# Router of a mixture of experts: the first quad's one-hot from place and expert number, row parts and gathers in another order, a later wait for zeroed operands

### What is the reference?

```python
x = layer_norm(DN_ALPHA * h + mixed, ln1_g[l], ln1_b[l])
g_logits = (xt @ w_group + b_group).astype(f32)
grp = jnp.argmax(g_logits, axis=-1)
...
top_v, top_i = lax.top_k(e_in_grp, TOP_K)
weights = (jax.nn.softmax(top_v, axis=-1) * p_grp).reshape(n_asg)
expert = (grp[:, None] * EXPERTS_PER_GROUP + top_i).reshape(n_asg)
...
gate, up = jnp.split(xb @ w_gate_up[e], 2, axis=-1)
return (jax.nn.silu(gate) * up) @ w_down[e]
...
x = layer_norm(DN_ALPHA * x + ffn, ln2_g[l], ln2_b[l])
```

### Which lines change?

The counts leave the first quad's path: its one-hot is made from the expert number and the place alone (a row is expert times 64 plus place; places of 64 and more get a large number, and so fall outside). The full destinations follow later, for the other quads. TensorE does the places first and the counts after; ScalarE copies the counts. One low part is made ahead of the one-hot and three behind it; the gathers take high parts ahead of low parts. The wait for zeroed operands moves from before the first expert to its combine. Part of the layer norm's statistics is taken ahead of the last tile's product.

```diff
--- before.py
+++ after.py
@@ -289,11 +289,12 @@
         r_, at_ = {}, 64
         for name, n in (("lg", 72), ("gl", 8), ("gt", 8), ("g1", 8), ("ge", 8), ("em", 64), ("tmp", 64), ("tmp2", 64), ("o1", 64),
                         ("o2", 64), ("gtop", 2), ("top1", 2), ("top2", 2), ("place", 2), ("ev", 2), ("pg", 2),
-                        ("w1", 2), ("w2", 2), ("dest", 4), ("cnt", 32), ("nb", 32), ("end", 32), ("beg", 32),
+                        ("w1", 2), ("w2", 2), ("dest", 4), ("first", 4), ("over", 64), ("cnt", 32), ("nb", 32), ("end", 32), ("beg", 32),
                         ("eb", MAXB - NE), ("e64", 32), ("cmp", (MAXB - NE) * 32)):
             r_[name] = m_r[:, at_:at_ + n]
             at_ += n
         assert at_ <= NP_COLS, at_
+        FAR = float(2 * MAXB * SLOTS)
         m_P = x_lo[:, 512:512 + 2 * QUAD]
         m_xT = moe_room(KT * QUAD)
         m_PW = moe_room(8 * P)
@@ -341,6 +342,7 @@
             sem(n) for n in ("ln1_out", "ln1_in", "ln1_cols", "stats_made", "ln_std", "x_scale", "x2_gained", "x2_ready"))
         route_in, route_exp, m_ready, table_ready = (
             sem(n) for n in ("route_in", "route_exp", "m_ready", "table_ready"))
+        late_turned = sem("late_turned")
         rows_lo, g_full, g_made = sem("rows_lo"), sem("g_full"), sem("g_made")
         p_made, pw_made, pw_turned, parts_made, moved = (
             sem(n) for n in ("p_made", "pw_made", "pw_turned", "parts_made", "moved"))
@@ -1060,6 +1062,8 @@
                     x = turn(ps[x_tiles[p][0]][:, m % 4 * P:(m % 4 + 1) * P], xs)
                     if m % 4 == 3:
                         x.then_inc(full[x_tiles[p][0]], 1)
+                    if m == 6:
+                        x.then_inc(late_turned, 1)
                 for p in range(2):
                     xs = h[:, m * TA + p * P:m * TA + (p + 1) * P]
                     r = mm(ps[t_route[0]][:, p * 64:p * 64 + 36], xs, w_route[:, m * 36:(m + 1) * 36],
@@ -1074,10 +1078,11 @@
 
             for j in range(4):
                 project(u0 + j, T, 2 * j, X, SEQ, x_base=None if j else 88,
-                        between=(lambda: tokens_2(2)) if j == 3 else None)
+                        between=(lambda: tokens_2(2)) if j == 3 else None,
+                        within=(lambda: tokens(6)) if j == 3 else None)
                 if 1 <= j < 3:
                     tokens_2(j - 1)
-            tokens_2(3)
+            tokens(7)
 
 
             pe.wait_ge(y_ready, 1)
@@ -1089,39 +1094,39 @@
             for _ in range(4):
                 mm(ps[0][:, :], m_zero, cst[:, 0:512], False, False)
             pe.wait_ge(m_ready, 1)
+            M0, both = m_r[:, 0:32], m_r[:, 0:64]
+            t = plan["pos"].at(0)
+            bank = free(t)
+            experts = C("iota", 0, 32, slice(0, 1)).rearrange("p (a n) -> p a n", a=1).to_broadcast([1, 2, 32])
+            for at in (0, 64):
+                mm(bank[:, at:at + 64], C("upper"), both, True, False)
+                m = mm(bank[:, at + 32:at + 64], C("ones"), M0, False, at == 0)
+            mm(bank[:, 64:128].rearrange("p (a n) -> p a n", a=2), C("iota", SLOTS, SLOTS + 1, slice(0, 1)).to_broadcast([1, P]),
+               experts, False, True).then_inc(full[t[0]], 1)
             t = plan["cnt"].at(0)
             bank = free(t)
-            M0, M1 = m_r[:, 0:32], m_r[:, 32:64]
             mm(bank[:, 0:32], C("ones"), M0, True, False)
-            mm(bank[:, 0:32], C("ones"), M1, False, True).then_inc(full[t[0]], 1)
-            t = plan["pos"].at(0)
-            bank = free(t)
-            mm(bank[:, 0:32], C("upper"), M0, True, True)
-            mm(bank[:, 32:64], C("upper"), M1, True, False)
-            mm(bank[:, 32:64], C("ones"), M0, False, True)
-            for p, left in enumerate(((("upper", M0),), (("upper", M1), ("ones", M0)))):
-                at = slice(64 + 32 * p, 96 + 32 * p)
-                for i, (name, M) in enumerate(left):
-                    mm(bank[:, at], C(name), M, i == 0, False)
-                m = mm(bank[:, at], C("iota", SLOTS, SLOTS + 1, slice(0, 1)).to_broadcast([1, P]), C("iota", 0, 32, slice(0, 1)),
-                       False, True)
-            m.then_inc(full[t[0]], 1)
+            mm(bank[:, 0:32], C("ones"), m_r[:, 32:64], False, True).then_inc(full[t[0]], 1)
 
             for _ in range(3):
                 mm(ps[0][:, :], m_zero, cst[:, 0:512], False, False)
 
-            def gather(q, n):
+            def gather(q, n, parts=(0, 1)):
 
                 bank = ps[GATHER[q]]
-                if q == 3:
+                if q == 3 and 0 in parts:
                     pe.wait_ge(g_made, 4 * n + 1)
-                for j in range(2):
-                    kt = 2 * q + j
+                for low in parts:
+                    x = (m_xhi, m_xlo)[low]
                     for p in range(2):
-                        for x in (m_xhi, m_xlo):
+                        if low and len(parts) == 1:
+                            pe.wait_ge(rows_lo, 2 * (q // 2) + p + 1)
+                        for j in range(2):
+                            kt = 2 * q + j
                             m = mm(bank[:, j * QUAD:(j + 1) * QUAD], x[p][:, kt * P:(kt + 1) * P],
-                                   m_P[:, p * QUAD:(p + 1) * QUAD], p == 0 and x is m_xhi, p == 1 and x is m_xlo)
-                m.then_inc(g_full, 1)
+                                   m_P[:, p * QUAD:(p + 1) * QUAD], low == p == j == 0, low == 1 and p == 1)
+                if 1 in parts:
+                    m.then_inc(g_full, 1)
 
             def combine(s, ps_of=(0, 1), ys=m_y):
 
@@ -1167,6 +1172,8 @@
                 for p in range(2):
                     m = turn(ps[7][:, p * P:(p + 1) * P], m_PW[:, (2 * s + p) * P:(2 * s + p + 1) * P])
                 m.then_inc(pw_turned, 1)
+                if s == 0:
+                    pe.wait_ge(y_ready, 2)
                 combine(s - 1, (0,))
 
                 pe.wait_ge(evac[5], E_BASE[5] + b + 1)
@@ -1201,10 +1208,14 @@
             pe.wait_ge(p_made, 1)
             for i in (4, 5, 6):
                 pe.wait_ge(evac[i], E_BASE[i])
-            for q in range(4):
-                pe.wait_ge(rows_lo, 2 if q < 2 else 4)
-                gather(q, 0)
-            pe.wait_ge(y_ready, 2)
+            gather(0, 0, (0,))
+            gather(1, 0, (0,))
+            gather(0, 0, (1,))
+            gather(1, 0, (1,))
+            gather(2, 0, (0,))
+            gather(2, 0, (1,))
+            gather(3, 0, (0,))
+            gather(3, 0, (1,))
             def quads(first, end):
 
                 with pe.Fori(first, end) as quad:
@@ -1573,6 +1584,8 @@
             nc.scalar.activation(r_["ge"], r_["ge"], ACT.Exp).then_inc(route_exp, 1)
             act.wait_ge(route_in, 2)
             nc.scalar.activation(r_["ev"], r_["ev"], ACT.Exp).then_inc(route_exp, 1)
+            t = plan["cnt"].at(0)
+            nc.scalar.activation(r_["cnt"], filled(t)[:, 0:32], ACT.Copy).then_inc(evac[t[0]], 1)
 
 
             def gathered(q, n):
@@ -2235,26 +2248,34 @@
             own()
             for i in range(KT):
                 to_x(i, tile(zg, i, SEQ), SEQ)
+
+            def stats_of(p, part, n=1):
+                at = (LN_STATS, 288)[p] + 6 * part
+                return small[:, at:at + 6 * n]
+
             did(v.tensor_scalar(m_alpha, C("ident"), ALPHA, None, ALU.mult))
             v.memset(m_zero, 0.0).then_inc(y_ready, 1)
             for i in range(QUAD // P):
                 did(v.tensor_scalar(m_iota[:, i * P:(i + 1) * P], C("iota"), float(i * P), None, ALU.add))
-            did(v.tensor_scalar(r_["e64"], C("iota", 0, 32), 1.0, float(SLOTS), ALU.add, ALU.mult))
+            did(v.tensor_scalar(r_["e64"], C("iota", 0, 32), float(SLOTS), FAR + SLOTS, ALU.mult, ALU.add))
             did(v.tensor_copy(meta_i[0:1, 0:NE], C("iota", 0, NE, slice(0, 1))))
             for i in range(KT):
                 split_to(plan["wo"][0] + i // 2 + 1)
                 if i == 6:
                     for p in range(2):
-                        v.bn_stats(small[:, LN_STATS + 12 * p:LN_STATS + 12 * p + 6], filled(plan["xtok"].at(2 * p))[:, :])
+                        v.bn_stats(stats_of(p, 0), filled(plan["xtok"].at(2 * p))[:, :])
+                if i == 7:
+                    dve.wait_ge(late_turned, 2)
+                    for p in range(2):
+                        v.bn_stats(stats_of(p, 1), ps[plan["xtok"].at(2 * p + 1)[0]][:, 0:384])
                 t = plan["wo"][1].at(i)
                 v.scalar_tensor_tensor(tile(h, i, SEQ), tile(h, i, SEQ), ALPHA, filled(t)[:, 0:SEQ], ALU.mult, ALU.add)\
                     .then_inc(evac[t[0]], 1)
             for p in range(2):
-                last = v.bn_stats(small[:, LN_STATS + 12 * p + 6:LN_STATS + 12 * p + 12],
-                                  filled(plan["xtok"].at(2 * p + 1))[:, :])
-            then(last)
+                last = did(v.bn_stats(stats_of(p, 2), filled(plan["xtok"].at(2 * p + 1))[:, 384:512]))
+            own()
```

(91 more changed lines are left out.)

### Where does the old version spend its time?

One profiled execution on the slowest core, in us unless ns is written; L12 is line 12 of the kernel. 1 busy time (PEld: TensorE's weight loads), 2 busy tenths in 40 slices (PEclk: granted clock), 3 DMA queues, 4 the chain that ended last, 5 costly groups with the idle time before them and its releaser, 6 DMA issues.

```text
span 1804.4 us, 31906 instructions
## 1 busy us (share of the span) xinstructions
PE 1752.5 (97%) x12556; PEld 1418.9 (79%) x12556; DVE 1077.5 (60%) x1919; ACT 705.9 (39%) x1119; POOL 21.2 (1%) x26
## 2 busy tenths in 40 slices
PE   9999999999999999999999999998999999999996
PEld 8999989799999999998899998997953333333332
DVE  6775565787665877669787756868772222222223
ACT  5434453463444534455644446855321101110110
POOL 0000000000000000000000001000020000000000
PEclk9999999999999999999999999998999999999998
DMA  6445333444553355531245545442769999999996
GB/s 235 181 168 199 128 136 146 63 149 173 177 201 135 140 186 195 196 141 53 94 181 180 208 176 187 141 164 94 326 251 397 429 427 428 427 427 429 427 428 259
DMA packets 42339, 409.71 MB, mean 227 GB/s; under 512 B 5304, under 2 KB 5304, under 8 KB 7056
## 3 DMA queue, kind: packets, MB, share of 16 engines
q1 hardware_dynamic: 40032, 402.21, 57.1%
q0 software_dynamic: 1936, 5.79, 1.6%
q10 hardware_dynamic: 288, 0.52, 0.1%
HBM read 405.87 MB, written 2.63 MB: 226 GB/s over the span
## 4 chain that ended last, share of the span: by engine, by line
PE 84%; DVE 10%; DMA 4%; ACT 1%; issue 1%; DVEq 0%; SPq 0%; ACTq 0%
PE ps L598 82%; DMA soon<-w_gate_up 4%; PE ps L602 2%; DVE w_lo L1655 1%; DVE h L1761 1%; DVE x_lo L1717 1%; DVE h L1765 1%; DVE rs L1697 1%; DVE arena L2028 1%; DVE arena L2056 0%; DVE small L2034 0%; DVE small L2033 0%; DVE arena L2185 0%; DMA raw<-w_units 0%; DVE zg L1725 0%
## 5 line engine op out<-in xcount | busy, mean ns | idle before, releaser
L598 PE MATMUL ps<-x_hi,w_hi 128*128 128x256 f32 (+1 forms) x2144 | 617.0, 288 | 13.1 <-DVE x_lo L1715 5.0
L598 PE MATMUL ps<-x_lo,w_hi 128*128 128x256 f32 (+1 forms) x2144 | 610.8, 285 | 0.0
L598 PE MATMUL ps<-x_hi,w_lo 128*128 128x256 f32 (+1 forms) x2144 | 609.2, 284 | 0.0
L1655 DVE TENSOR_TENSOR w_lo<-raw,w_hi 128x1024 fp32r<-128x1024 f32 (+1 forms) x352 | 441.1, 1292 | 76.8 <-ACT w_hi L1257 76.6
L598 PEld LDWEIGHTS ps<-x_hi,w_hi 128*128 128x128 f32 x2144 | 403.9, 188 | 24.8 <-issue 9.2
L1257 ACT ACTIVATE w_hi<-raw 128x1024 fp32r<-128x1024 f32 (+1 forms) x352 | 379.7, 1112 | 107.9 <-PE ps L598 83.2
L598 PEld LDWEIGHTS ps<-x_hi,w_lo 128*128 128x128 f32 x2144 | 405.9, 189 | 0.0
L598 PEld LDWEIGHTS ps<-x_lo,w_hi 128*128 128x128 f32 x2144 | 404.9, 189 | 0.2
L598 PE MATMUL ps<-hid_hi,w_hi 128*128 128x272 f32 (+1 forms) x720 | 206.0, 286 | 0.7 <-DVE hid_lo L1717 0.3
L598 PE MATMUL ps<-hid_hi,w_lo 128*128 128x272 f32 (+1 forms) x720 | 204.6, 284 | 0.0
L598 PE MATMUL ps<-hid_lo,w_hi 128*128 128x272 f32 (+1 forms) x720 | 204.0, 283 | 0.0
(11 more groups left out here) (329 smaller groups left out, 1973.2 us busy)
## 6 DMA issues: line engine op xcount, KB each, us to landing
raw<-w_units SPq DMA_DIRECT2D x144, 1024.0 KB, 4.8
soon<-w_gate_up SPq DMA_DIRECT2D x34, 2048.0 KB, 18.2
late<-w_gate_up SPq DMA_DIRECT2D x30, 2048.0 KB, 18.3
raw<-w_out_units SPq DMA_DIRECT2D x32, 1408.0 KB, 6.0
soon<-w_down SPq DMA_DIRECT2D x16, 2048.0 KB, 18.6
late<-w_down SPq DMA_DIRECT2D x16, 2048.0 KB, 18.4
bias_rows<-kT POOLq DMA_DIRECT2D x1, 1536.0 KB, 33.4
cst<-table SPq DMA_DIRECT2D x1, 1448.0 KB, 11.9
```

Source lines behind the costliest of these rows:

```text
L598: return nc.tensor.matmul(out_ap, lhsT, rhs, start=start, stop=stop, skip_group_check=True)
L1655: v.tensor_tensor(part(w_lo, c, 0, n), raw_slot(u, j * n, n), part(w_hi, c, 0, n).bitcast(F32), ALU.subtract).then_inc(lo_made, 1)
```

### How long did it take before?

| what | before |
|---|---|
| time, median of 3 (lowest to highest) | 1805.36 us (1804.65 to 1805.83) |
| the profiled execution's own time | 1806.25 us |
| its span in the profile | 1804.4 us |
| mean granted TensorE clock, of full speed | 0.989 |
| TensorE matmul busy | 1752.5 us (97%) |
| VectorE busy | 1077.5 us (60%) |
| ScalarE busy | 705.9 us (39%) |
| GpSimd busy | 21.2 us (1%) |
| DMA, GB/s in slices 27 to 33 of 40 | 94, 326, 251, 397, 429, 427, 428 |

### Faster or slower?

Slower: a run takes 0.72% more time than it did.

The changed kernel takes 1818.37 us (median of 4, 1817.21 to 1823.61) against 1805.59 us before (median of 4, 1804.65 to 1808.67). The ratio is 1.0072, with a 95% interval of 1.0058 to 1.0086: the change made the kernel slower, by 10.5 to 15.5 us.

The account below looks back on a forecast made before the run. From the router on, the expert weights' full-rate DMA stream and its restart, which depends on TensorE, were taken to set the end. The sum was 1805.4 + 6.6 = 1812.0 us, with a range of 1804.5 to 1814.5.

Parts of the forecast that it names:

- mechanism up to TensorE's wait: First expert: GpSimd's passes hold up VectorE ahead of its first product, so the gathers' gain is wasted as TensorE's wait.
- the delay of the product: VectorE's first product of the first expert, at 1344.74 before, slips to 1351 or 1352, about 7 us late.
- The gathers and the first expert come 2 us earlier: Router to first expert: one-hot and gathers about 2 us earlier, first expert's matmuls near 1334.8 instead of 1336.86.
- VectorE's list grows by 1.7 us: VectorE ahead of its first product: second set of destinations, two small passes and a short wait, about 1.7 us.
- GpSimd's passes, now released before VectorE's product, hold up its one-hots and weights: Second quad's preparations: four passes of about 2.4 us, released near 1342.5 instead of 1344.85, hold up VectorE.
- About two operations get through between passes, so the product slips by about 7 us: VectorE beside GpSimd's passes: about two operations between passes, first product at 1351 or 1352, about 7 us late.
- A shift of the first expert goes to the end nearly one for one: From the router on: weight rooms come free when an expert's matmuls begin, so the end shifts nearly one for one.

### Why was the prediction wrong?

The main cause of the 12.8 us: with the change, GpSimd's four layer-norm passes, released by the first silu, run beside VectorE's four one-hot operations for the second quad, and each of these is held up until a pass ends (9.75 us for what takes 1.50 undisturbed). VectorE's first expert product comes 9.3 us late for it and TensorE stands still for 11.08 us. With the passes released by the second silu instead, and nothing else changed, the changed kernel took 1809.30 us instead of 1818.37.

The prediction was 1812.0 us in a range of 1804.5 to 1814.5. Its direction and its mechanism up to TensorE's wait held. The size was too small, and the time lies outside the range: one term, the delay of the product, was mis-sized, and another, TensorE's lower clock after the wait, was left out.

- *The gathers and the first expert come 2 us earlier.* They did: the expert's matmuls by 1.92 us, and the silu by 1.92, counted from the seventh tile's sum, the last operation ahead of the change.
- *VectorE's list grows by 1.7 us.* It grew by 2.1: the second quad's one-hot starts 29.58 us behind the seventh tile's sum instead of 27.47.
- *GpSimd's passes, now released before VectorE's product, hold up its one-hots and weights.* They held up the four one-hot operations; the four operations for the weights came behind the last pass. The passes began 1.9 us earlier than before, 0.4 us later than predicted. The Trainium skill, in "SBUF — State Buffer", section "Who interferes with whom", says that VectorE and GpSimd share one pair of ports to the SBUF, held for a whole instruction, and that a VectorE operation takes it in a two-port mode, or with two inputs in the SBUF while the GpSimd instruction reads there, not when it has at most one input there outside such a mode. The traces agree: the one-hot operations on SBUF tiles took 2.4 to 2.6 us each beside passes of 2.34 to 2.40 us, and in the kernel before the product and the sum that read a PSUM bank took 0.42 and 0.41 us while a pass ran. In which mode an operation ran, the traces don't show.
- *About two operations get through between passes, so the product slips by about 7 us.* This is the term that was mis-sized. In the row of one-hot operations exactly one got through for each pass: four operations, four passes, 8.25 us lost, with the 1.29 us of the weights still to come behind the last pass. 2.1 us of longer list and 8.25 us of waiting, less the 1.0 us that VectorE was idle ahead of its product before, are 9.3 us, which is the product's delay in the trace. With the last two passes moved behind the second silu the first pair still took 4.81 us and the second 0.88, and the product came 5.2 us late instead of 9.3.
- *A shift of the first expert goes to the end nearly one for one.* It did for the delay of the product: the weight load that waits for the down projection behind it was issued 10.7 us later, and the end came 10.8 us later. But the prediction left out that TensorE came back slower from its wait. Its granted clock was 0.50 (1.2 GHz) from 1360 to 1363 us and 0.85 in the 4 us after that, where before it was 1.00. The matmuls from the product's transpose to the next expert took 6.00 us instead of 4.52, which is 1.5 us on the path. 9.3 and 1.5 are the 10.8 us by which the end comes later in the trace, counted from the seventh tile's sum.

That the list alone is not the cause is shown twice. In the kernel before, whose list is unchanged, the passes released 5 us earlier cost 10.7 us (1816.46 us, ratio 1.0062). And in the changed kernel with the passes released by the second silu the product is only 1.0 us late. In the traces this 1.0 us is what the change costs by itself: its 1.92 us on TensorE is met by a VectorE that arrives later, and turns into a wait of 2.86 us. The longer list therefore costs about a microsecond, and moves VectorE into the passes' way; the passes do the rest.

Still open is a small part. Of the 12.8 us between the medians the traces place 10.8, and 2.0 stay unplaced. The kernel before with its passes released by the second silu took 1808.16 us, ratio 1.0019 with an interval from 1.0001 to 1.0037, though its trace shows only 0.6 us more from the changed stretch on. And of the 3.5 us by which the changed kernel with the passes released by the second silu lies above the kernel before, the trace accounts for 1.3. The stretch ahead of the change is not steady: over the six traces the seventh tile's sum starts between 1312.22 and 1319.88 us. Whether the missing parts lie there is not shown.

### What carries over to other kernels?

When a stage is brought forward, look at what its end releases on other engines, and at what the engine beside it will be doing at that earlier time: here 1.9 us gained on TensorE, with a list of VectorE's longer by 2.1, moved GpSimd's passes onto VectorE's preparations and cost 9. An engine that has 1.0 us of idle time ahead of the product that the critical engine waits for is on the critical path as soon as its list grows by more than that, however low its busy share is. And work that nobody waits for soon, as GpSimd's passes here, is best released by an event behind the busy stretch, not by the first one that is safe: here the later event gave back 9 of the 12.8 us.

### What did the runs show of the hardware?

Beside a row of GpSimd passes a row of VectorE operations advanced by about one operation for each pass. In the changed kernel two pairs took 4.83 and 4.92 us beside four passes of 2.34 to 2.40 us. In the kernel before with its passes released 5 us earlier, four shorter operations (0.28 us undisturbed) took 2.51, 0.28, 2.48 and 2.43 us beside three passes, so there one slipped through between two of them. GpSimd lost little in return: its passes took 2.34 to 2.54 us in all of these traces. The profile books the wait as VectorE's busy time (10.93 of 11 us).

TensorE's granted clock stayed at 1.00 through a wait of 2.86 us and was at 0.50 after waits of 7.04, 7.42 and 11.08 us. What that cost afterwards was 1.5 to 2.3 us, and most after a wait of 7.42 us, not after the longest.
